# A stage boundary of a two-layer decoder trunk, cut into finer parts

### What does this kernel compute?

```python
def rms_norm(x, gain):
    x32 = x.astype(jnp.float32)
    y = x32 * lax.rsqrt(jnp.mean(x32 * x32, axis=-1, keepdims=True) + EPS)
    return (y * gain.astype(jnp.float32)).astype(x.dtype)

def swiglu(h, w_gate, w_up, w_down):
    return (jax.nn.silu(h @ w_gate) * (h @ w_up)) @ w_down

def sandwich(x, mod, i, ln_pre, ln_post, fn, res_w):
    shift, scale, gate = mod[:, i, 0][:, None, :], mod[:, i, 1][:, None, :], mod[:, i, 2][:, None, :]
    h = rms_norm(x, ln_pre[i]) * (1 + scale) + shift
    return x + res_w * gate * rms_norm(fn(h), ln_post[i])

def reference(...):
    c_act = jax.nn.silu(c)
    for l in range(DEPTH):
        mod = (c_act @ ada_w[l] + ada_b[l]).reshape(bsz, N_SUB, 3, D_MODEL)
        x = sandwich(x, mod, 0, ..., lambda h: swiglu(h, ffn_w_gate[l, 0], ffn_w_up[l, 0], ffn_w_down[l, 0]), FFN_RES)
        x = sandwich(x, mod, 1, ..., lambda h: token_mixing(h, ...), 1.0)
        x = sandwich(x, mod, 2, ..., lambda h: swiglu(h, ffn_w_gate[l, 1], ffn_w_up[l, 1], ffn_w_down[l, 1]), FFN_RES)
    return x
```

### What does the change do?

Five things change in `boundary` and around it. (1) y of a tile lies in two banks of PSUM: ScalarE squares the low bank while VectorE gates the high one, and then the two swap; the mean square of the low bank becomes the bias of the square root of the high one. (2) x is scaled half on ScalarE, half on VectorE (`scale_high`). (3) h is shifted, rounded and split in quarters of two chunks, and TensorE waits for each quarter. (4) `sum_cols` moves from before the transposes of tile 0 to behind them. (5) The transposes of tile 1 stand later among the matmuls of tile 0, and ScalarE's `hi_parts(l, k + 2)` stands behind the work on h of tile 1 instead of between its scaling and its shift. VectorE's two `lo_parts` keep their place at the end. The first h and the last residual go through the same helpers.

```diff
@@ -318,9 +320,17 @@
 
             return l * 4 * NSUB + (3, 7, 11, 15)[s]
 
-        def h_part(half, t):
-
-            return slice(0, P), slice(4 * half, 4 * half + 4), slice(t * P, t * P + P)
+        def h_part(q, t):
+
+            return slice(0, P), slice(2 * q, 2 * q + 2), slice(t * P, t * P + P)
+
+        def quarter(l, s, t, q):
+
+            return ((l * NSUB + s) * TOK + t) * 4 + q + 1
+
+        def y_bank(l, s, t, half):
+
+            return ((l * NSUB + s) * TOK + t) * 2 + half + 1
 
         def branch_out(it, t):
 
@@ -568,34 +578,43 @@
                 else:
 
                     act.wait_ge(unit_used, used(l, (FFN_UNITS, FFN_UNITS + MIX_UNITS, LAYER_UNITS)[s] - 1))
-                act.activation(junk.rearrange("p (a b) -> p a b", b=512), ps[:, 2 * t:2 * t + 2, :],
-                               ACT.Square, accum_out=stat[:, 4 + t:5 + t]).then_inc(y_squared, 1)
-                act.wait_ge(y_squared, (l * NSUB + s) * 2 + t + 1)
-                act.activation(stat[:, 6 + t:7 + t], stat[:, 4 + t:5 + t], ACT.Sqrt, scale=1.0 / D,
-                               bias=eps_t[:, 0:1]).then_inc(yrms_done, 1)
+                act.activation(junk[:, 0:512], ps[:, 2 * t, :], ACT.Square, accum_out=stat[:, 4 + t:5 + t]).then_inc(y_squared, 1)
+                act.wait_ge(y_squared, y_bank(l, s, t, 0))
+                own.done(act.activation(stat[:, 8 + t:9 + t], stat[:, 4 + t:5 + t], ACT.Identity, scale=1.0 / D, bias=eps_t[:, 0:1]))
+                act.wait_ge(y_gated, (l * NSUB + s) * TOK + t + 1)
+                act.activation(junk[:, 512:D], ps[:, 2 * t + 1, :], ACT.Square, accum_out=stat[:, 10 + t:11 + t]).then_inc(y_squared, 1)
+                act.wait_ge(y_squared, y_bank(l, s, t, 1))
+                act.activation(stat[:, 6 + t:7 + t], stat[:, 10 + t:11 + t], ACT.Sqrt, scale=1.0 / D,
+                               bias=stat[:, 8 + t:9 + t]).then_inc(yrms_done, 1)
 
             def scale_x(l, s, t):
 
                 act.wait_ge(xinv_ready, (l * NSUB + s) * 2 + t + 1)
-                act.activation(xs[:, t, :], x[:, t, :], ACT.Copy, scale=stat[:, t:t + 1]).then_inc(xs_ready, 1)
-
-            def shift_high(l, s, t):
+                act.activation(xs[:, t, 0:512], x[:, t, 0:512], ACT.Copy, scale=stat[:, t:t + 1]).then_inc(xs_ready, 1)
+
+            def shift_quarter(l, s, t, q):
 
                 act.wait_ge(h_ps, (l * NSUB + s) * 4 + 2 * t + 2)
-                for c in range(4):
-                    kc = 4 + c
+                for kc in (2 * q, 2 * q + 1):
+                    c = kc - 4
                     ins = act.activation(hbuf[:, kc, t * P:t * P + P], ps[:, 2 * t + 1, c * P:c * P + P], ACT.Identity,
                                          scale=mod_a[:, s % 3, kc:kc + 1], bias=modc[:, s % 3, kc:kc + 1])
-                own.counted(ins)
-
-            def round_h(l, s, t, half):
-
-                part = h_part(half, t)
-                if half:
-                    act.wait_ge(act_own, own.n)
-                else:
-                    act.wait_ge(h32_ready, (l * NSUB + s) * 2 + t + 1)
+                own.done(ins)
+
+            def round_quarter(l, s, t, q):
+
+                part = h_part(q, t)
+                if q < 2:
+                    act.wait_ge(h32_ready, ((l * NSUB + s) * TOK + t) * 2 + q + 1)
                 act.activation(h_hi[part], hbuf[part], ACT.Copy).then_inc(hhi_ready, 1)
+
+            def high_h(l, s, t):
+
+                round_quarter(l, s, t, 0)
+                round_quarter(l, s, t, 1)
+                for q in (2, 3):
+                    shift_quarter(l, s, t, q)
+                    round_quarter(l, s, t, q)
 
             def sqrt_table():
 
...
@@ -609,15 +628,11 @@
                 scale_x(l, s + 1, 0)
                 rms_of_y(l, s, 1)
                 act.wait_ge(mod_made, mods_before(l, s + 1))
-                round_h(l, s + 1, 0, 0)
-                shift_high(l, s + 1, 0)
-                round_h(l, s + 1, 0, 1)
+                high_h(l, s + 1, 0)
                 rms_of_x(l, s + 1, 1)
                 scale_x(l, s + 1, 1)
+                high_h(l, s + 1, 1)
                 hi_parts(l, k + 2)
-                shift_high(l, s + 1, 1)
-                round_h(l, s + 1, 1, 0)
-                round_h(l, s + 1, 1, 1)
                 hi_parts(l, k + 3)
 
             def ffn(l, f):
...
@@ -854,30 +865,46 @@
                 dve.wait_ge(xrms_done, (l * NSUB + s) * 2 + t + 1)
                 dve.reciprocal(stat[:, t:t + 1], stat[:, 2 + t:3 + t]).then_inc(xinv_ready, 1)
 
-            def shift_low(l, s, t):
+            def scale_high(l, s, t):
+
+                dve.wait_ge(xinv_ready, (l * NSUB + s) * 2 + t + 1)
+                dve.tensor_scalar(out=xs[:, t, 512:D], in0=x[:, t, 512:D], scalar1=stat[:, t:t + 1], scalar2=None,
+                                  op0=ALU.mult).then_inc(xs_high, 1)
+
+            def shift_quarter(l, s, t, q):
 
                 dve.wait_ge(h_ps, (l * NSUB + s) * 4 + 2 * t + 1)
-                for c in range(4):
+                for c in (2 * q, 2 * q + 1):
                     ins = dve.tensor_scalar(out=hbuf[:, c, t * P:t * P + P], in0=ps[:, 2 * t, c * P:c * P + P],
                                             scalar1=mod_a[:, s % 3, c:c + 1], scalar2=modc[:, s % 3, c:c + 1],
                                             op0=ALU.mult, op1=ALU.add)
                 ins.then_inc(h32_ready, 1)
 
-            def low_h(l, s, t, half):
-                dve.wait_ge(hhi_ready, (l * NSUB + s) * 4 + 2 * t + half + 1)
-                part = h_part(half, t)
+            def low_quarter(l, s, t, q):
+                dve.wait_ge(hhi_ready, quarter(l, s, t, q))
+                part = h_part(q, t)
                 dve.tensor_tensor(h_lo[part], hbuf[part], h_hi[part].bitcast(F32), ALU.subtract).then_inc(hlo_ready, 1)
 
             def gate_copy(l, s):
                 dve.wait_ge(g_ps, l * NSUB + s + 1)
                 own.counted(dve.tensor_copy(gate_sb, ps[:, GU:GU + 2, :]))
 
-            def gated(l, s, t):
-
-                dve.wait_ge(y_squared, (l * NSUB + s) * 2 + t + 1)
-                dve.wait_ge(dve_own, own.n)
-                own.counted(dve.tensor_tensor(xs[:, t, :].rearrange("p (a b) -> p a b", b=512), ps[:, 2 * t:2 * t + 2, :],
-                                              gate_sb, ALU.mult))
+            def gated(l, s, t, half):
+
+                if half:
+                    if t == 0:
+                        dve.wait_ge(y_half, l * NSUB + s + 1)
+                    else:
+                        dve.wait_ge(unit_used, used(l, (FFN_UNITS, FFN_UNITS + MIX_UNITS, LAYER_UNITS)[s] - 1))
+                    dve.wait_ge(dve_own, own.n)
+                else:
+                    dve.wait_ge(y_squared, y_bank(l, s, t, 0))
+                hs = slice(512 * half, 512 * half + 512)
+                ins = dve.tensor_tensor(xs[:, t, hs], ps[:, 2 * t + half, :], gate_sb[:, half, :], ALU.mult)
+                if half:
+                    ins.then_inc(y_gated, 1)
+                else:
+                    own.counted(ins)
 
             def invert_y(l, s, t):
 
@@ -887,25 +914,34 @@
             def residual(l, s, t):
 
                 dve.wait_ge(dve_own, own.n)
+                dve.wait_ge(y_gated, (l * NSUB + s) * TOK + t + 1)
                 dve.scalar_tensor_tensor(out=x[:, t, :], in0=xs[:, t, :], scalar=stat[:, 4 + t:5 + t], in1=x[:, t, :],
                                          op0=ALU.mult, op1=ALU.add).then_inc(x_done, 1)
 
             def boundary(l, s, k):
 
-                gated(l, s, 0)
+                gated(l, s, 0, 1)
+                gated(l, s, 0, 0)
                 invert_y(l, s, 0)
                 residual(l, s, 0)
                 invert_x(l, s + 1, 0)
-                gated(l, s, 1)
-                shift_low(l, s + 1, 0)
+                scale_high(l, s + 1, 0)
+                gated(l, s, 1, 1)
+                shift_quarter(l, s + 1, 0, 0)
+                shift_quarter(l, s + 1, 0, 1)
+                low_quarter(l, s + 1, 0, 0)
+                gated(l, s, 1, 0)
+                low_quarter(l, s + 1, 0, 1)
                 invert_y(l, s, 1)
-                low_h(l, s + 1, 0, 0)
                 residual(l, s, 1)
-                low_h(l, s + 1, 0, 1)
+                low_quarter(l, s + 1, 0, 2)
+                low_quarter(l, s + 1, 0, 3)
                 invert_x(l, s + 1, 1)
-                shift_low(l, s + 1, 1)
-                low_h(l, s + 1, 1, 0)
-                low_h(l, s + 1, 1, 1)
+                scale_high(l, s + 1, 1)
+                shift_quarter(l, s + 1, 1, 0)
+                shift_quarter(l, s + 1, 1, 1)
+                for q in range(4):
+                    low_quarter(l, s + 1, 1, q)
                 lo_parts(l, k + 2)
                 lo_parts(l, k + 3)
 
...
@@ -1276,7 +1312,8 @@
                 if l < DEPTH - 1:
                     boundary(l, 2, LAYER_UNITS)
             for t in range(TOK):
-                gated(DEPTH - 1, 2, t)
```

(32 more changed lines are left out.)

### Where does the old version spend its time?

How to read it: one execution, slowest core, us unless ns; L and a number is a source line. 1 busy time by engine, 2 the same in 40 slices (tenths; PEclk the granted TensorE clock), 3 DMA queues, 4 the chain that set the end, 5 groups by cost and what they waited for, 6 DMA issues and landing times.

```text
span 1477.7 us, 18579 instructions
## 1 busy us (share of the span) xinstructions
PE 1369.8 (93%) x7413; PEld 1152.2 (78%) x7413; DVE 994.6 (67%) x1411; ACT 714.9 (48%) x954; POOL 1.2 (0%) x9
## 2 busy tenths in 40 slices
PE   3799999999998898999989999989999889899998
PEld 2688888998776686888877888889977668778886
DVE  5677875587877655677745887656788766555453
ACT  3434434454676446343455343364466754543432
POOL 0000000000000000000000000000000000000000
PEclk9999999999999999999989999999999999999999
DMA  9898983844454443788817998637334545265550
GB/s 343 311 317 296 318 306 96 220 128 141 146 200 171 154 159 127 267 284 270 275 57 239 313 317 306 220 112 207 143 115 143 210 160 171 68 228 188 195 176 29
DMA packets 207813, 300.29 MB, mean 203 GB/s; under 512 B 11847, under 2 KB 153935, under 8 KB 205680
## 3 DMA queue, kind: packets, MB, share of 16 engines
q1 hardware_dynamic: 204760, 296.49, 59.2%
q10 hardware_dynamic: 2968, 2.62, 0.6%
HBM read 298.00 MB, written 1.07 MB: 202 GB/s over the span
## 4 chain that ended last, share of the span: by engine, by line
PE 73%; DVE 11%; ACT 9%; issue 4%; DMA 2%; SPq 1%; ACTq 0%; DVEq 0%
PE ps L1289 22%; PE ps L1291 22%; PE ps L1290 22%; ACT w_hi L556 3%; DVE w_lo L823 2%; PE ps L1302 2%; PE ps L1363 1%; DMA arena<-in_ada_w 1%; DVE arena L1269 1%; ACT arena L669 1%; PE ps L1328 1%; DVE arena L861 1%; DVE arena L879 1%; ACT arena L666 1%; DVE arena L1176 1%
## 5 line engine op out<-in xcount | busy, mean ns | idle before, releaser
L823 DVE TENSOR_TENSOR w_lo<-w_raw,w_hi 128x2048 fp32r<-128x2048 f32 x204 | 466.3, 2289 | 177.4 <-ACT w_hi L556 176.5
L556 ACT ACTIVATE w_hi<-w_raw 128x2048 fp32r<-128x2048 f32 x204 | 389.6, 1910 | 169.9 <-PE ps L1291 149.7
L1289 PE MATMUL ps<-w_hi,h_hi 128*128 128x512 f32 (+2 forms) x1056 | 412.0, 390 | 32.1 <-DVE h_lo L869 28.1
L1290 PE MATMUL ps<-w_lo,h_hi 128*128 128x512 f32 (+2 forms) x1056 | 403.5, 382 | 0.0
L1291 PE MATMUL ps<-w_hi,h_lo 128*128 128x512 f32 (+2 forms) x1056 | 403.4, 382 | 0.0
L1289 PEld LDWEIGHTS ps<-w_hi,h_hi 128*128 128x128 f32 x1056 | 203.8, 193 | 72.0 <-issue 36.8
L1291 PEld LDWEIGHTS ps<-w_hi,h_lo 128*128 128x128 f32 x1056 | 203.1, 192 | 38.5
L1290 PEld LDWEIGHTS ps<-w_lo,h_hi 128*128 128x128 f32 x1056 | 203.7, 193 | 34.9
L1289 PE MATMUL ps<-w_hi,act_hi 128*128 128x512 f32 x480 | 190.2, 396 | 0.0
L1291 PE MATMUL ps<-w_hi,act_lo 128*128 128x512 f32 x480 | 188.8, 393 | 0.0
L1290 PE MATMUL ps<-w_lo,act_hi 128*128 128x512 f32 x480 | 188.7, 393 | 0.0
(11 more groups left out here) (190 smaller groups left out, 1318.8 us busy)
## 6 DMA issues: line engine op xcount, KB each, us to landing
w_raw<-in_w_in SPq DMA_DIRECT2D x104, 512.0 KB, 4.5
arena<-in_ada_w SPq DMA_DIRECT2D x48, 1024.0 KB, 7.5
w_raw<-in_ffn_w_gate SPq DMA_DIRECT2D x88, 512.0 KB, 3.8
w_raw<-in_ffn_w_up SPq DMA_DIRECT2D x88, 512.0 KB, 5.0
w_raw<-in_ffn_w_down SPq DMA_DIRECT2D x88, 512.0 KB, 4.4
arena<-in_ada_w SPq DMA_DIRECT2D x24, 512.0 KB, 6.4
w_raw<-in_w_branch SPq DMA_DIRECT2D x24, 512.0 KB, 4.7
arena<-in_ada_w SPq DMA_DIRECT2D x16, 768.0 KB, 6.9
```

The source lines that it names most:

```text
L556: act.activation(w_hi[:, u % RING, :], w_raw[:, u % RAW, :], ACT.Copy).then_inc(hi_ready, 1)
L823: dve.tensor_tensor(w_lo[:, u % RING, :], w_raw[:, u % RAW, :], w_hi[:, u % RING, :].bitcast(F32), ALU.subtract).then_inc(lo_ready, 1)
L1289: pe.matmul(out_, lh, rh, start=first, stop=False, skip_group_check=True)
L1290: pe.matmul(out_, lh, rl, start=False, stop=False, skip_group_check=True)
```

### What were the times without the change?

| | before |
|---|---|
| time, median of 3 runs | 1479.91 us (1478.48 to 1481.26) |
| the profiled execution: time, span | 1479.51 us, 1477.7 us |
| mean granted TensorE clock | 0.978 of full speed |
| busy: PE (matmul) | 1369.8 us, 93% |
| busy: PEld (weight load) | 1152.2 us, 78% |
| busy: DVE (VectorE) | 994.6 us, 67% |
| busy: ACT (ScalarE) | 714.9 us, 48% |
| DMA moved | 300.29 MB, mean 203 GB/s |

### Faster or slower?

Faster: a run takes 0.7% less time than it did.

| | before | after |
|---|---|---|
| time, median | 1479.74 us of 4 runs (1478.48 to 1481.26) | 1469.44 us of 4 runs (1468.37 to 1470.25) |
| the profiled execution: time, span | 1479.51, 1477.7 us | 1470.25, 1468.5 us |
| mean granted clock | 0.978 | 0.983 |
| busy PE / DVE / ACT | 1369.8 / 994.6 / 714.9 us | 1366.9 / 1005.7 / 720.7 us |

The ratio is 0.993, with a 95% interval of 0.9912 to 0.9947: faster by 10.3 us. Run once more beside a second set of the kernel before, the changed kernel took 1472.54 us against 1479.65, a ratio of 0.9942 (0.9925 to 0.9959).

A forecast was written before the change was run, and what follows sets the result against it. TensorE was taken to be starved at boundaries by a serial ScalarE and VectorE chain; 1.5 to 3 us at three FFN entries, 2.5 at two mixer entries and 0.4 sum to about 12, giving 1467.5 us, range 1457 to 1476.

The forecast's parts named there:

- the entries into an FFN: The three boundaries into an FFN: each was put at 1.5 to 3 us won.
- The serial chain bounds TensorE at a boundary: At boundaries TensorE waits for ScalarE and VectorE, 28.1 us for h_lo; shortening starts tile 0 about 3 us earlier, tile 1 near 1281.5.
- Half is given back behind the splits: Into an FFN, splits of weight units 2 and 3 delay the SiLU product to 1291.2; 3 of 6 us stay.
- The fall of the clock: While TensorE idles some 4 us for the SiLU product, its clock may fall there, taking 1 to 2 us more.
- The entries into the mixer: The two boundaries into the mixer: about 2.5 us each, as sixteen columns leave the path but unit 2 comes late.
- the last residual: The last residual of the program: 0.4 us won.
- the total of 12 us: Sum of the gains at the boundaries into FFN and mixer and the last residual: about 12 us.

### Why was the prediction right in its sum, and where its terms were off?

**The main cause.** At a boundary TensorE was starved by a serial chain on ScalarE and VectorE. The change shortens it and takes the column sums off its path, and won 5.8 us up to the first product of tile 1 at the last entry into an FFN (16.3 us behind the whole y of tile 0, 22.1 before), and 4.1 us at an entry into the mixer (18.1 against 22.2). Over the five boundaries that point came 25 us sooner. The kernel gained 10.3 us (7.1 in a second comparison), because most of it was given back behind h: at the entries into an FFN the roundings and subtractions of weight units 2 and 3, which stood behind all work on h, made TensorE wait 3.7 us for the SiLU product where it had waited 1.0, and its clock fell to half behind that wait. With the split of unit 3 moved behind the SiLU product the kernel took 1458.6 us instead of 1469.4; the same moves in the kernel before changed nothing (1480.4 against 1480.3). With only the rounding of unit 2 put back between the scaling of x and the work on h of tile 1, the changed kernel took 1460.0 us, and as it is, run beside it, 1472.5: moving that rounding lost time.

**The serial chain bounds TensorE at a boundary: right.** The wait for h_lo fell from 28.1 to 6.4 us. The forecast put tile 0 about 3 us earlier, and it is 2.9 (8.90 against 11.78 us behind the whole y); it put tile 1 at 1281.5, and it is at 1281.9 on the time axis of the kernel before. Between tile 0 and the wait for the SiLU product the granted clock was 1.00, where it had been 0.50 for 4.6 us, as forecast.

**The parts need each other, which the forecast left unsaid.** The kernel before with the column sums alone moved took 1480.03 us, no gain: TensorE waited for the scaled x in their place. The changed kernel with the sums back in front of the transposes took 1477.3 us, a gain of 3.0 us. The last boundary before had both ends of that race within 0.3 us of each other: x was scaled at 1272.27 (1.15 us from 1271.12), and the sums gave way to the transposes at 1272.53.

```profile
1271.12 1.15 ACT L580 ACTIVATE arena<-x,stat 128x1024 f32<-128x1024 f32 x1 [0.23 <-DVE stat L855]
...
1272.53 1.04 PE L1316 MATMUL ps<-ident,arena 128*128 128x128 f32 x8
```

**Half is given back behind the splits: right, and this step carried the forecast.** It put TensorE's wait for the SiLU product at some 4 us and the product at 1291.2 on the axis of the kernel before; measured were 3.7 us, the product's end at 1291.2 and step 1 at 1291.3. The order of each engine's list does this: VectorE had its two subtractions (4.50 us) ahead of the product, and they waited for ScalarE's roundings. The Trainium skill, page "TensorE: Matmul & The Clock Gate", section "Architectural detail: the array is 16× 32×32, not 1× 128×128", says that ScalarE and VectorE take their instructions strictly first in, first out; the trace agrees, as the product starts at the end of the subtractions (1281.84, to their recorded 1281.92), though the SiLU was done at 1281.17.

**The fall of the clock was counted too lightly.** The forecast said that it might come behind that wait and take 1 to 2 us, and kept 1.5 to 3 us at each entry into an FFN. It came at all three entries, in both traces of the changed kernel. Against the kernel before, the three were ahead by 2.6, 3.3 and 3.15 us at step 1 and by 0.9, 1.6 and 0.5 us behind the slow matmuls, which ran at a granted clock of 0.50, the lower of the two levels, 1.2 GHz. So the price was 1.6 us twice, as forecast, and 2.7 us at the last entry; that entry gave back 1.6 us in the second trace. What failed is the weight given to the fall: the three entries kept 3.0 us in all where about 7 were forecast.

**The entries into the mixer were put too high.** The forecast was 2.5 us each; with the mixer behind them they kept 1.1 and 0.3 us. The lead over the kernel before shrank there too. In the first layer it was 2.8 us when y of tile 0 was whole, 6.9 at the first product of tile 1, 4.2 some 60 us later, with no fall of the clock between these last two in either trace. The refill of the raw weight buffers is asked for by the same late splits. The first of these refills in the kernel before and after, and the rounding that waits for one:

```profile
266.43 3.12 SPq L449 DMA_DIRECT2D w_raw<-in_w_in  x4
...
272.74 1.91 ACT L556 ACTIVATE w_hi<-w_raw 128x2048 fp32r<-128x2048 f32 x1 [2.38 <-DMA w_raw<-in_w_in]
```

```profile
263.28 3.12 SPq L459 DMA_DIRECT2D w_raw<-in_w_in  x4
...
268.38 1.91 ACT L566 ACTIVATE w_hi<-w_raw 128x2048 fp32r<-128x2048 f32 x1 [2.87 <-DMA w_raw<-in_w_in]
```

Here the lead is 3.2 and 4.4 us, not 6.9: TensorE's matmuls came sooner than the weights behind them. With the rounding of unit 2 back in its old place the refill was asked for at 261.87 and that rounding ran at 267.07, 1.4 and 1.3 us sooner, with y whole at the same time to 0.1 us, and the lead some 60 us later was 5.6 us instead of 4.2. So the place of that rounding takes about 1.5 us here; that it does so through the refills is read from these rows and was not isolated.

**What made up the sum.** In the pair of traces 9.2 us lie between the kernels: 3.0 at the entries into an FFN, 1.4 at the two into the mixer with the mixer behind them, 1.2 in the first h of the program, where TensorE waits 2.4 us for h_lo instead of 3.9, and 3.2 in two stretches behind column sums and gate rows where the clock fell before and not after. The start was no term of the forecast, and the last was not the change's doing as far as the traces show: a second trace of the changed kernel has one of those two falls again. The remaining 0.4 us are spread over the rest; 0.2 of it is the last residual, put at 0.4. The Trainium skill says on the same page, section "What's actually happening", that the point at which the clock changes varies from run to run with the phase in which the work meets the chip's free-running monitor; the two traces of one kernel, 0.78 and 1.00 in the same 6 us, agree that it varies, and no run here shows what sets it. So it is partly luck that the total of 12 us was near the measured 10.3: the entries into FFN and mixer, put at 12 us, kept 4.4, and 4.4 us came from places that the forecast did not name.

### What carries over to other kernels?

When a serial chain in front of the matrix engine is shortened, write down what each helper engine has behind that chain in its own list, up to the next thing that the matrix engine waits for; that work is now the chain. Here work that had been hidden (4.5 us of subtractions, 3.7 us of roundings) became the wait, and one rounding left in its gap of ScalarE, or one split put behind the product, was worth as much as the whole rewrite. Two ends of a race that lie within 0.3 us of each other have to be moved together.

### What did the runs show of the hardware?

At the entries into an FFN of the changed kernel, waits of 3.7 us for the SiLU product, behind a busy stretch of wide matmuls, were each followed by a granted clock of 0.50, and the wait is then paid a second time, with 1.6 to 2.7 us in the matmuls behind it. There a wait of 2.24 us (rounding of unit 2 put back) left the clock at 1.00, and so did 1.5 us (split of unit 3 behind the product). So 1.5 us less wait was worth 3.1 us at two of the entries, and 4.2 at the last.

The length of the wait alone does not decide it. In the kernel before with only the column sums moved, a wait of 2.25 us stands at the first product of all three entries into an FFN, behind a wait of 1.3 to 1.4 us, eight transposes and 1.90 us of column sums. The clock fell at two of them and not at the third (0.52, 1.00 and 0.71 in the 6 us behind the wait):

```profile
560.13 0.77 PE L1289 MATMUL ps<-w_hi,h_hi 128*128 128x512 f32 x1 [2.25 <-DVE h_lo L869]
```

```profile
560.10:566.30 6.20, 6.17 (x15) 4.92 (x16) 1.94 (x3) 5.47 (x8) 0.00 (x0) 0.52 0.01 3
765.70:772.00 6.30, 6.26 (x31) 5.26 (x32) 3.32 (x7) 6.00 (x10) 0.00 (x0) 1.00 0.00 0
1278.10:1284.00 5.90, 5.90 (x19) 4.65 (x20) 1.91 (x3) 5.45 (x8) 0.00 (x0) 0.71 0.00 0
```

The clock also fell with no idle time in front of it: before the change TensorE was busy for all of 6.00 us (236 to 242) at a mean clock of 0.72, behind 5.7 us of column sums and gate rows. The same instructions kept 1.00 in one trace of the changed kernel and not in another. Such a fall of 3.4 us costs about 1.7 us, so single traces of this kernel differ by a few of them. The mean clock does not tell the whole of it: with the split of unit 3 moved behind the SiLU product, the profiled execution took 1466.6 us at a mean clock of 0.982, and the other executions 1457.8 to 1459.0 us at 0.980. What made it longer stays open.
